# A decoder layer on eight cores: its opening loads in seven transfers instead of twelve

## The chip, the cores and the metric

The kernel runs on all eight cores of one Trainium2 chip. Each core has a TensorE (PE) for matrix products, a VectorE (DVE), a ScalarE (ACT), a GpSimd (POOL), a SyncE (SP) that here only issues transfers, and 16 DMA engines that carry them. The time is the device time of the slowest of the eight cores, in microseconds, as the median of several executions.

## The reference

One decoder layer on 512 tokens of width 1024, float32: two token mixers side by side, then cross-attention over 256 memory tokens, then a gated feed-forward network.

```python
h = rms_norm(x, g_mix[l])
proj = h @ w_in[l]
c_q, c_kv, k_r, sb_q, sb_k, sb_v, gate_a, gate_b = jnp.split(proj, split_points, axis=-1)
...
o_a = blocked_attend(mla_block, q_a, k_a, v_a)
o_b = blocked_attend(stick_breaking_block, sb_q, sb_k, sb_v)
merged = (jax.nn.sigmoid(gate_a + b_gate[l, 0]) * (o_a @ w_a_proj[l])
          + jax.nn.sigmoid(gate_b + b_gate[l, 1]) * (o_b @ w_b_proj[l]))
x = x + merged @ w_o[l]
...
x = x + xo @ w_xo[l]
hf = rms_norm(x, g_ffn[l])
x = x + (jax.nn.silu(hf @ w_gate[l]) * (hf @ w_up[l])) @ w_down[l]
return rms_norm(x, g_final)
```

## The kernel before

Each core owns 64 of the 512 tokens and makes the final output of those alone. What all tokens are needed for (keys and values of the two mixers, keys and values of the memory) every core computes in full. Nothing passes between the cores. Every core reads all weights, 68.5 MB, so the program is one long stream of weight transfers, and TensorE works through them as they come.

The weights come as 67 units of up to 1 MB (`UNITS`), laid out in memory in the order in which they are used. A unit goes to a place in SBUF, its slot (`SLOT`, 23 of them), and can be issued once the earlier user of that slot is done; SP waits for `unit_done` (a semaphore that TensorE raises behind each unit) or for another sign that the place is free. SP issues in program order, so one waiting issue holds all that follow.

The opening is the product of all tokens with the first half of the value columns (`VC` = 336 columns), summed over eight k tiles of 128 features. Its inputs are x, transposed, in eight k tiles of 128x512 (256 KB each), and the units 0 and 1 ("va"), which hold 336 columns for k 0 to 3 and for k 4 to 7 (168 KB per k tile). For float32 precision each operand is split in a high and a low part. For each k the engines do this:

- ACT, in this order: `h_hi` from `x_t` (line 784), `x_sq` from `x_t` (line 786, not for k = 0), `w_hi` from `w_raw` (line 776).
- DVE, in this order: `h_lo` (line 1005, which waits for ACT's `h_hi` and `x_sq` of that k), `w_lo` (line 991, waits for `w_hi`), and an addition of squares (line 997).
- PE: `values`, twelve matmuls of 128x336 (lines 358 to 360), once `w_lo` and `h_lo` of that k are there. `values(0, True)` takes k 0 to 3 and `values(1, True)` k 4 to 7. Line 458 comes behind them.

All engines run in program order. `X_CHUNKS` says which k tiles of x travel in one transfer, and `V_PIECES` the same for the two value units; each transfer has a semaphore of its own (`x_in`, `va_in`, and `raw_in` for the last piece of a unit), which is full when the whole transfer has landed. `x_chunk` issues one from line 327, `va_piece` from line 332, `unit` from line 323. Behind the opening SP issues `xo` (the core's own 64 tokens of x), then the units from `U_SBK1` on, which is one of 1 MB.

Of the kernel before, what the change touches and what calls it, by code (L numbers as in the profile page):

```python
# [70 lines left out]
PIECES = (4, 4, 2, 1, 1, 2, 1, 2, 1, 1)  # L71
WARM = 13

X_CHUNKS = ((0, 1), (1, 2), (2, 3), (3, 4), (4, 6), (6, 8))
X_CHUNK = [c for c, (k0, k1) in enumerate(X_CHUNKS) for _ in range(k0, k1)]
V_PIECES = (((0, 1), (1, 2), (2, 3), (3, 4)), ((0, 2), (2, 4)))

HI_SLOT = (0, 1, 0, 1, 0, 0, 0, 0, 0, 0)

# [9 lines left out]
def build(nc, x, xo, mem, small, ukv, stream, out):  # L89
    with ExitStack() as ctx:  # L90
# [18 lines left out]
        def sem(name):  # L109
            return ctx.enter_context(nc.semaphore(name))  # L110
# [100 lines left out]
        raw_in = [sem(f"raw_in{s}") for s in range(SLOTS)]  # L211
        x_in = [sem(f"x_in{c}") for c in range(len(X_CHUNKS))]
        va_in = [[sem(f"va_in{s}{p}") for p in range(len(V_PIECES[s]) - 1)] for s in range(2)]
        warm_ok, last_in = sem("warm_ok"), sem("last_in")
# [77 lines left out]
        @block.sync  # L292
        def _(sp_q):
            def unit(u):

                if SLOT[u] in SLOT[:u]:
                    sp_q.wait_ge(unit_done, max(v for v in range(u) if SLOT[v] == SLOT[u]) + 1)
                elif SLOT[u] == S_HIGH:
                    sp_q.wait_ge(unit_done, U_VB + 1)
                elif SLOT[u] in (S_HH, S_HH + 1):  # L300
                    sp_q.wait_ge(unit_done, U_SBK2 + 1)
                elif SLOT[u] in (S_C, S_C + 1):
                    sp_q.wait_ge(s_min_ok, PAIRS)
                elif SLOT[u] == S_H:
                    sp_q.wait_ge(unit_done, U_XK)
                elif SLOT[u] == S_B:
                    sp_q.wait_ge(z_mm, 2)
                elif SLOT[u] == S_Q:
                    sp_q.wait_ge(uv_mm, 1)
                    sp_q.wait_ge(z_ok, PAIRS)  # L310
                elif SLOT[u] == S_A:
                    sp_q.wait_ge(a_t_mm, PAIRS)
                elif SLOT[u] in (S_P, S_V):
                    sp_q.wait_ge(pvb_mm, 2)
                elif SLOT[u] in (S_HI, S_MEM):
                    sp_q.wait_ge(unit_done, U_XV2 + 1)
                c = UNITS[u][1]
                if u == U_END - 1:
                    for i, done in enumerate((last_in, raw_in[SLOT[u]])):
                        part = stream[OFFS[u] + i * P * c // 2:OFFS[u] + (i + 1) * P * c // 2]  # L320
                        sp_q.dma_start(w_raw[SLOT[u]][:, i * c // 2:(i + 1) * c // 2], part.rearrange("(p c) -> p c", p=P)).then_inc(done, 16)
                    return
                sp_q.dma_start(w_raw[SLOT[u]][:, 0:c], stream[OFFS[u]:OFFS[u + 1]].rearrange("(p c) -> p c", p=P)).then_inc(raw_in[SLOT[u]], 16)

            def x_chunk(c):
                k0, k1 = X_CHUNKS[c]
                sp_q.dma_start(x_t[:, k0:k1, :], x[P * k0 * S:P * k1 * S].rearrange("(p k n) -> p k n", p=P, n=S)).then_inc(x_in[c], 16)

            def va_piece(s, p):
                k0, k1 = V_PIECES[s][p]  # L330
                done = va_in[s][p] if p < len(va_in[s]) else raw_in[s]
                sp_q.dma_start(w_raw[s][:, k0 * VC:k1 * VC],
                               stream[OFFS[s] + P * k0 * VC:OFFS[s] + P * k1 * VC].rearrange("(p c) -> p c", p=P)).then_inc(done, 16)

            for k in range(4):
                x_chunk(k)
                va_piece(0, k)
            for n in range(2):
                x_chunk(4 + n)
                va_piece(1, n)  # L340
            sp_q.dma_start(xo_t[:, :, :], xo).then_inc(xo_in, 16)
            unit(U_SBK1)
            unit(U_CQ)
            for u in [*range(U_VB, U_G), U_G + 1, U_G + 2, U_G, *range(U_G + 3, U_END)]:
                unit(u)

                if u == U_SBQ:
                    sp_q.dma_start(w_kv[:, :], ukv).then_inc(ukv_in, 16)
                    sp_q.dma_start(mem_t[:, :, :], mem).then_inc(mem_in, 16)
            for i in range(2):  # L350
                sp_q.wait_ge(y_ok, i + 1)
                sp_q.dma_start(out[:, i * 256:(i + 1) * 256], y_t[:, i * 256:(i + 1) * 256]).then_inc(y_out, 16)
            sp_q.wait_ge(y_out, 32)
# [401 lines left out]
        def _(act):  # L755
# [10 lines left out]
            def split_hi(s, piece=0):  # L766
                u = SPLIT[s]
                if s < 2 and piece < V_PIECES[s][-1][0]:
                    act.wait_ge(va_in[s][[k0 <= piece < k1 for k0, k1 in V_PIECES[s]].index(True)], 16)
                else:  # L770
# [567 lines left out]
```

## Time and profile before

| | before |
|---|---|
| median of 3 executions | 233.47 us (232.63 to 250.21) |
| the profiled execution | 233.4 us |
| its span, from the first to the last instruction, slowest core (core 4) | 231.4 us |
| spans of the other cores | 226.8 to 230.8 us |
| busy: PE, DVE, ACT, POOL | 219.9, 118.1, 78.1, 17.9 us |
| bytes moved, mean rate | 73.01 MB, 316 GB/s |

The span is 2.0 us shorter than the time of the same execution. PE is busy for 95% of the span by a model of its pipelined matmuls. The DMA engines are busy for 90% or more in 36 of the page's 40 slices; they are below that in the first, the thirteenth and the last two. All times within the trace are microseconds from the first instruction, on core 4 where no other core is named. The transfers of the opening carry 3392 KB in all (2048 KB of x and 1344 KB of weights), counted in units of 1024 bytes as in the rows on issues.

### The profile page before, as it was taken

The numbers are of one execution on the slowest core, as the hardware profiler recorded it, in microseconds if no ns is written. First come the engines' busy times: TensorE is split into PE (matmuls) and PEld (weight loads), VectorE is DVE, ScalarE is ACT, GpSimd is POOL, SyncE is SP. The second block draws the span as 40 slices with busy tenths as digits, with TensorE's granted clock in tenths as the row PEclk, the third lists the DMA queues.
The fourth block names the chain that finished last, engine by engine and source line by source line (L and its number), as shares of the span: only waits on it lengthen the run. The fifth ranks groups of instructions, "written<-read, shape, count | busy, mean of one in ns | idle before, by whom it ended". The sixth has DMA issues, their size and how long they took to land.

```text
span 231.4 us, 3456 instructions; the slowest of 8 cores (226.8 to 231.4 us)
## 1 busy us (share of the span) xinstructions
PE 219.9 (95%) x1416; PEld 147.7 (64%) x1416; DVE 118.1 (51%) x190; ACT 78.1 (34%) x150; POOL 17.9 (8%) x29
## 2 busy tenths in 40 slices
PE   8889999999999999999998999999999999999682
PEld 8779868995786353387895966874343333565461
DVE  1679769922935489987865234222351454150001
ACT  3878543406220491399504041221211101110001
POOL 2000006980001200000000000000000000000000
PEclk9999999999999999999999999999999999999999
DMA  6999999999998999999999999999999999999931
GB/s 160 255 338 331 330 352 329 345 337 324 327 334 276 280 307 344 340 353 330 337 355 337 341 338 331 357 343 327 350 296 338 331 346 353 344 347 333 342 137 45
DMA packets 12111, 73.01 MB, mean 316 GB/s; under 512 B 1472, under 2 KB 2240, under 8 KB 4160
## 3 DMA queue, kind: packets, MB, share of 16 engines
q1 hardware_dynamic: 11952, 72.75, 94.1%
q8 instruction: 11, 0.18, 0.3%
q10 hardware_dynamic: 144, 0.05, 0.2%
q14 instruction: 4, 0.03, 0.1%
HBM read 72.53 MB, written 0.26 MB: 315 GB/s over the span
## 4 chain that ended last, share of the span: by engine, by line
PE 73%; DMA 18%; DVE 2%; ACT 2%; SPq 2%; issue 1%; DVEq 0%; ACTq 0%
PE ps L385 21%; DMA w_raw<-stream 15%; PE ps L358 10%; PE ps L359 9%; PE ps L360 9%; PE ps L396 5%; DMA x_t<-x 4%; PE ps L368 2%; PE ps L427 2%; PE ps L634 2%; PE ps L724 2%; PE ps L598 1%; PE ps L567 1%; DVE w_lo L991 1%; PE ps L624 1%; PE ps L688 1%
## 5 line engine op out<-in xcount | busy, mean ns | idle before, releaser
L385 PE MATMUL ps<-w_raw,h_f 128*64 128x512 f32 (+1 forms) x192 | 39.7, 561 | 0.0
L991 DVE TENSOR_TENSOR w_lo<-w_raw,w_hi 128x336 fp32r<-128x336 f32 (+3 forms) x19 | 21.2, 1122 | 13.1 <-ACT w_hi L776 12.9
L385 PEld LDWEIGHTS ps<-w_raw,h_f 128*64 128x64 f32 x192 | 13.0, 137 | 21.3 <-issue 19.7
L724 PE MATMUL ps<-w_raw,f_t 128*64 128x256 f32 x176 | 20.3, 381 | 3.4 <-DMA w_raw<-stream 3.4
L776 ACT ACTIVATE w_hi<-w_raw 128x336 fp32r<-128x336 f32 (+3 forms) x19 | 18.4, 974 | 13.1 <-PE ps L360 12.1
L358 PE MATMUL ps<-w_hi,h_hi 128*128 128x336 f32 x64 | 21.0, 328 | 1.6 <-DVE w_lo L991 1.4
L360 PE MATMUL ps<-w_hi,h_lo 128*128 128x336 f32 x64 | 20.3, 317 | 0.0
L359 PE MATMUL ps<-w_lo,h_hi 128*128 128x336 f32 x64 | 20.2, 316 | 0.0
L724 PEld LDWEIGHTS ps<-w_raw,f_t 128*64 128x64 f32 x176 | 13.3, 137 | 10.0 <-issue 5.3
L1241 DVE TENSOR_SCALAR f_s<-f_e 128x256 f32<-128x256 f32 (+1 forms) x6 | 1.7, 283 | 27.2 <-ACT f_e L942 27.2
L385 PE MATMUL ps<-w_raw,h_own 128*64 128x512 f32 x64 | 14.2, 595 | 0.0
L358 PEld LDWEIGHTS ps<-w_hi,h_hi 128*128 128x128 f32 x64 | 12.0, 188 | 2.7 <-DVE w_lo L991 2.6
L358 PE MATMUL ps<-h_hi,w_hi 128*128 128x512 f32 x32 | 12.9, 404 | 0.0
L360 PE MATMUL ps<-h_hi,w_lo 128*128 128x512 f32 x32 | 12.5, 391 | 0.0
L359 PE MATMUL ps<-h_lo,w_hi 128*128 128x512 f32 x32 | 12.5, 390 | 0.0
L359 PEld LDWEIGHTS ps<-w_lo,h_hi 128*128 128x128 f32 x64 | 12.1, 189 | 0.0
L360 PEld LDWEIGHTS ps<-w_hi,h_lo 128*128 128x128 f32 x64 | 12.0, 188 | 0.0
L947 ACT ACTIVATE act_row<-ps,rs_f 128x512 f32<-128x512 f32 (+1 forms) x6 | 3.9, 651 | 22.4 <-PE ps L385 22.4
L1252 DVE SCALAR_TENSOR_TENSOR y_t<-ps,rs_end,gain_row 128x256 f32<-128x256 f32 x2 | 0.9, 480 | 19.3 <-ACT rs_end L761 19.3
L358 PE MATMUL ps<-mem_hi,w_hi 128*128 128x256 f32 x32 | 9.7, 303 | 0.8 <-DVE w_lo L991 0.8
L385 PEld LDWEIGHTS ps<-w_raw,h_own 128*64 128x64 f32 x64 | 4.4, 137 | 8.9 <-issue 8.9
L1242 DVE RECIPROCAL f_s<-f_s 128x256 f32<-128x256 f32 (+1 forms) x6 | 9.7, 1620 | 0.2
(227 smaller groups left out, 392.7 us busy)
## 6 DMA issues: line engine op xcount, KB each, us to landing
w_raw<-stream SPq DMA_DIRECT2D x61, 1024.0 KB, 16.3
w_raw<-stream SPq DMA_DIRECT2D x2, 672.0 KB, 17.4
x_t<-x SPq DMA_DIRECT2D x4, 256.0 KB, 5.3
x_t<-x SPq DMA_DIRECT2D x2, 512.0 KB, 9.3
mem_t<-mem SPq DMA_DIRECT2D x1, 1024.0 KB, 23.8
w_raw<-stream SPq DMA_DIRECT2D x2, 512.0 KB, 31.3
w_raw<-stream SPq DMA_DIRECT2D x1, 768.0 KB, 28.0
w_raw<-stream SPq DMA_DIRECT2D x4, 168.0 KB, 6.0
```

Of the source, the lines that this page charges most:

```text
L358: pe.matmul(acc, l_hi, r_hi, start=start, stop=False)
L359: pe.matmul(acc, l_hi, r_lo, start=False, stop=False)
L360: return pe.matmul(acc, l_lo, r_hi, start=False, stop=stop)
L368: last = pe.matmul(ps[bank][half, 0:n], acts[:, k_first + kk, :], w[:, kk * n:(kk + 1) * n], start=start and kk < 2, stop=stop and kk >= k ...
L385: last = pe.matmul(ps[bank][i * OWN:(i + 1) * OWN, 0:n], acts[:, k_first + kk, :], w[:, c:c + n], start=start and kk == 0, stop=stop and k ...
L396: last = pe.matmul(ps[bank][i * OWN:(i + 1) * OWN, 0:256], acts[:, k_first + kk, :], w[:, c:c + 256], start=start and kk == 0, stop=stop a ...
L427: last = pe.transpose(ps[bank][:, tok(k)], row[:, tok(k)], ident[:, :])
L634: last = pe.matmul(ps[bank][:, tok(i % 2)], sbv[:, t, tok(i)], stick_t[:, i, tok(t)], start=t == 0 and i % 2 == 0, stop=True, skip_group_c ...
L724: return pe.matmul(ps[5 + part][side * OWN:(side + 1) * OWN, 0:256], f_t[:, first + kk, :], w_raw[SLOT[u]][:, c:c + 256], start=False, sto ...
L776: act.activation(w_hi[HI_SLOT[s]][:, part], w_raw[SLOT[u]][:, part], ACT.Copy).then_inc(hi_ok, 1)
L991: dve.tensor_tensor(w_lo[SLOT[u]][:, part], w_raw[SLOT[u]][:, part], fl(w_hi[HI_SLOT[s]][:, part]), ALU.subtract).then_inc(lo_ok, 1)
L1242: steps.link(dve.reciprocal(s, s))
```

## The change

The twelve transfers of the opening become seven. x travels by pairs of k tiles (four transfers of 512 KB), unit 0 in two pieces of 336 KB, unit 1 whole (672 KB). The packets for one partition grow with them: 2048 to 4096 bytes for the k tiles 0 to 3 of x, 1344 to 2688 bytes for unit 0, 2688 to 5376 bytes for unit 1. The bytes in all are the same, and so is every instruction of the engines; the host lays x and the stream out by the same two tables.

```diff
-X_CHUNKS = ((0, 1), (1, 2), (2, 3), (3, 4), (4, 6), (6, 8))
+X_CHUNKS = ((0, 2), (2, 4), (4, 6), (6, 8))
 X_CHUNK = [c for c, (k0, k1) in enumerate(X_CHUNKS) for _ in range(k0, k1)]
-V_PIECES = (((0, 1), (1, 2), (2, 3), (3, 4)), ((0, 2), (2, 4)))
+V_PIECES = (((0, 2), (2, 4)), ((0, 4),))
...
-            for k in range(4):
-                x_chunk(k)
-                va_piece(0, k)
             for n in range(2):
-                x_chunk(4 + n)
-                va_piece(1, n)
+                x_chunk(n)
+                va_piece(0, n)
+            x_chunk(2)
+            va_piece(1, 0)
+            x_chunk(3)
```

On SP, at the very start of the program, the last part of the difference reads as follows (`w_raw_144` is the place of unit 0, `w_raw_146` that of unit 1):

```order
-L332 DMA w_raw_144<-stream 128x336
 L327 DMA x_t<-x 128x1024
-L332 DMA w_raw_146<-stream 128x672
+L332 DMA w_raw_144<-stream 128x672
 L327 DMA x_t<-x 128x1024
-L332 DMA w_raw_146<-stream 128x672
+L332 DMA w_raw_144<-stream 128x672
+L327 DMA x_t<-x 128x1024
+L332 DMA w_raw_146<-stream 128x1344
+L327 DMA x_t<-x 128x1024
 L341 DMA xo_t<-xo 128x512
```

The last two k tiles of x, which stood ahead of the last weights, now stand behind all of unit 1, and `xo` follows them with five issues fewer ahead of it.

On ACT the instructions keep their order and only their waits change. For k = 1 to 3 there stood before:

```order
L784 ACTIVATE h_hi<-x_t,par 128x512 [waits x_in1]
L786 ACTIVATE x_sq<-x_t 128x512
L776 ACTIVATE w_hi_131<-w_raw_144 128x336 [waits va_in01]
L784 ACTIVATE h_hi<-x_t,par 128x512 [waits x_in2]
L786 ACTIVATE x_sq<-x_t 128x512
L776 ACTIVATE w_hi_131<-w_raw_144 128x336 [waits va_in02]
L784 ACTIVATE h_hi<-x_t,par 128x512 [waits x_in3]
```

and for the same k there stands now:

```order
L784 ACTIVATE h_hi<-x_t,par 128x512 [waits x_in0]
L786 ACTIVATE x_sq<-x_t 128x512
L776 ACTIVATE w_hi_131<-w_raw_144 128x336 [waits va_in00]
L784 ACTIVATE h_hi<-x_t,par 128x512 [waits x_in1]
L786 ACTIVATE x_sq<-x_t 128x512
L776 ACTIVATE w_hi_131<-w_raw_144 128x336 [waits raw_in0]
L784 ACTIVATE h_hi<-x_t,par 128x512 [waits x_in1]
```

So k = 1 has nothing left to wait for once k = 0 has run, k = 2 waits for both weights of its pair, and k = 4 (where `va_in10` was the first half of unit 1) waits in the changed kernel for `raw_in1`, the whole of it. PE, DVE and POOL have the same instructions in the same order with the same waits.

## Rows read from the trace of the kernel before

**Rows 1.** Cores: span and mean granted TensorE clock of each core.

```profile
core 4: 231.4 us, clock 0.998
core 7: 226.8 us, clock 0.996
```

**Rows 2.** Waits, from 180 us to the end: engine and line, what for, us, times, longest.

```profile
PE ps L724 <- DMA w_raw<-stream: 3.4, 4, 1.4
```

**Rows 3.** Windows, core 4: length, busy time by engine, granted clock, DMA share, GB/s.

```profile
2.00:8.00 6.00, 5.24 (x31) 5.05 (x30) 2.24 (x4) 3.07 (x6) 0.00 (x0) 1.00 0.95 221
23.00:73.00 50.00, 50.00 (x291) 41.22 (x290) 32.39 (x60) 17.75 (x39) 13.97 (x17) 1.00 1.00 334
73.00:76.00 3.00, 3.00 (x9) 1.36 (x8) 0.69 (x1) 0.00 (x0) 1.87 (x2) 1.00 0.64 221
76.00:200.00 124.00, 122.65 (x800) 70.35 (x798) 64.51 (x94) 41.65 (x75) 0.69 (x1) 1.00 1.00 336
```

**Rows 4.** The same windows view of 73 to 76 us, cores 0 and 1.

```profile
73.00:76.00 3.00, 3.00 (x8) 1.15 (x7) 0.69 (x1) 0.00 (x0) 2.12 (x2) 1.00 0.47 158
73.00:76.00 3.00, 3.00 (x11) 1.26 (x13) 0.03 (x1) 0.00 (x0) 2.56 (x2) 1.00 0.89 292
```

**Rows 5.** Waits of SP's own queue between 72 and 75 us.

```profile
SPq L323 <- PE ps L360: 12.9, 1, 12.9
```

**Rows 6.** Timeline, ACT: start, us, engine, line, op, operands, idle before and releaser.

```profile
5.45 0.47 ACT L776 ACTIVATE w_hi<-w_raw 128x336 fp32r<-128x336 f32 x1
6.27 0.72 ACT L784 ACTIVATE h_hi<-x_t,par 128x512 fp32r<-128x512 f32 x1 [0.36 <-DMA x_t<-x]
7.72 0.49 ACT L776 ACTIVATE w_hi<-w_raw 128x336 fp32r<-128x336 f32 x1 [0.20 <-DMA w_raw<-stream]
12.14 0.48 ACT L776 ACTIVATE w_hi<-w_raw 128x336 fp32r<-128x336 f32 x1 [0.51 <-DMA w_raw<-stream]
13.39 0.72 ACT L784 ACTIVATE h_hi<-x_t,par 128x512 fp32r<-128x512 f32 x1 [0.76 <-DMA x_t<-x]
```

**Rows 7.** Timeline, SP's queue: the issues of two late pieces of the opening.

```profile
5.19 0.43 SPq L332 DMA_DIRECT2D w_raw<-stream  x1
5.67 0.85 SPq L327 DMA_DIRECT2D x_t<-x  x1
```

**Rows 8.** DMA issues of those two moments: count, KB, us from issue to landing.

```profile
w_raw<-stream SPq DMA_DIRECT2D x1, 336.0 KB, 9.1
x_t<-x SPq DMA_DIRECT2D x1, 512.0 KB, 10.0
```

**Rows 9.** Timeline, PE: first matmuls of k 0, 2, 3, 4, and what follows k 7.

```profile
6.88 0.42 PE L358 MATMUL ps<-w_hi,h_hi 128*128 128x336 f32 x1 [0.76 <-DVE w_lo L991]
11.10 0.42 PE L358 MATMUL ps<-w_hi,h_hi 128*128 128x336 f32 x1
13.22 0.42 PE L358 MATMUL ps<-w_hi,h_hi 128*128 128x336 f32 x1
15.99 0.42 PE L358 MATMUL ps<-w_hi,h_hi 128*128 128x336 f32 x1 [0.65 <-DVE w_lo L991]
23.48 0.95 PE L458 MATMUL ps<-ones,x_sq 128*128 128x1 f32 x8
```

**Rows 10.** Timeline, DVE and ACT: k 4 and k 5, the same instruction twice.

```profile
14.76 0.75 DVE L1005 SCALAR_TENSOR_TENSOR h_lo<-x_t,par,h_hi 128x512 fp32r<-128x512 f32 x1 [1.00 <-ACT x_sq L786]
16.57 0.75 DVE L1005 SCALAR_TENSOR_TENSOR h_lo<-x_t,par,h_hi 128x512 fp32r<-128x512 f32 x1
14.54 0.47 ACT L776 ACTIVATE w_hi<-w_raw 128x336 fp32r<-128x336 f32 x1
16.04 0.47 ACT L776 ACTIVATE w_hi<-w_raw 128x336 fp32r<-128x336 f32 x1
```

**Rows 11.** DMA packets in 2 to 8, 8 to 14 and 20 to 30 us.

```profile
DMA packets 979, 1.33 MB, mean 221 GB/s; under 512 B 233, under 2 KB 592, under 8 KB 979
DMA packets 728, 1.81 MB, mean 301 GB/s; under 512 B 78, under 2 KB 231, under 8 KB 728
DMA packets 576, 3.28 MB, mean 328 GB/s; under 512 B 63, under 2 KB 63, under 8 KB 371
```

## The prediction

> **What bounds the kernel now.** I read the cores first, to know whose trace counts: core 4 is the slowest, at full clock [rows 1]. Next came the waits at the end. In the last products (line 724) PE waits 3.4 us for weights [rows 2]; there the stream of transfers, not PE, sets the end. The question for a change at the start is therefore whether a stream that runs earlier at 10 us is still earlier at 220 us.
>
> The windows answer it. The DMA engines are full from 23 to 73 us and from 76 to 200 us, at 334 and 336 GB/s, but from 73 to 76 us their share is 0.64, at 221 GB/s [rows 3]: 3 x 0.36 = 1.1 us of idle DMA. Other cores show it too, with a share of 0.47 on core 0 and 0.89 on core 1, 1.6 and 0.3 us [rows 4]. The cause stands in SP's waits: its issue there had waited 12.9 us for PE's line 360 [rows 5], because the slots were still in use. The queue had run dry. What follows 73 us starts when PE frees the slots, not when the earlier transfers landed. So the end hangs on **when PE gets there**, and a stream that is ahead before 73 us only stands idle for longer. PE in turn is busy for 50.00 of the 50 us from 23 to 73 us [rows 3], with no wait for a transfer, so its time at 73 us is its time at the end of the opening plus fixed work.
>
> That leaves one number: when the opening's products end, now 23.48 us, the start of line 458 [rows 9].
>
> **The pace of the opening.** From k = 4 on PE never waits: (23.48 - 15.99) / 4 = 1.87 us for one k [rows 9]. DVE needs 16.57 - 14.76 = 1.81 us for one k, ACT 16.04 - 14.54 = 1.50 us [rows 10]. All three could keep step at 1.87 us from k = 0 if the data were there. Eight k at that pace are 14.96 us, so the products would end as now if PE began at 8.52 us and never waited. It begins at 6.88 us [rows 9], and loses the lead of 1.64 us to late data before k = 4. Hence the deadlines that leave the end where it is: k = 0 by 8.52, k = 2 by 12.26, k = 4 by 16.00, k = 6 by 19.74 us. From the start of `w_hi` to PE's first matmul of the same k it takes 13.22 - 12.14 = 1.08 us [rows 6, 9].
>
> **What the change removes.** Five issues, of 0.43 to 0.85 us each on SP [rows 7]. They lie beside the transfers already queued: the piece issued at 5.19 us lands 9.1 us later [rows 8], so no DMA engine waits for an issue there, and I count nothing. Packets: 256 fewer for x, 256 for unit 0, 128 for unit 1, and 16 small ones for each of five transfers, 720 in all. Their price is not in the trace alone, so I bound it. Sixteen engines at a share near 1 spend 96 x 0.95 / 979 = 93 ns on a packet of 1360 bytes (2 to 8 us), 96 / 728 = 132 ns on one of 2490 (8 to 14 us), 160 / 576 = 278 ns on one of 5690 (20 to 30 us) [rows 3, 11]. The first two give about 50 ns that don't depend on size, the last two about 20. So 720 x 20 to 50 / 16 = 0.9 to 2.3 us less work for the DMA engines. It could also be nearly nothing, if the 221 GB/s of the start is slow for another reason than packet size.
>
> **What the change adds.** The first operands come in larger pieces. Count the KB that have to land. Today x and weights of k 0 and 1 (848 KB) are in at 7.7 us, those of k 0 to 3 (1696 KB) at 12.1, x of k 4 and 5 (2208 KB) at 13.4 [rows 6]; 2544 KB are in at 5.19 + 9.1 = 14.3 and 3056 KB at 5.67 + 10.0 = 15.7 us [rows 7, 8]. In the changed kernel k = 0 needs 848 KB (it needed 424, and began `w_hi` at 5.45 [rows 6]), k = 2 needs 1696 KB, and k = 4 needs 2208 + 672 = 2880 KB, which today's curve reaches at 15.2 us.
>
> *Slow bound*: the bytes land as today. k = 0: 7.7 + 1.1 = 8.8. k = 2: 12.14 + 1.08 = 13.22, while PE is ready at 8.8 + 3.74 = 12.5. k = 4: 15.2 + 1.1 = 16.3, PE ready at 13.22 + 3.74 = 16.96, no wait. The last x, 3392 KB, is in by about 16.6 at the same pace; from `h_hi` to PE it takes 15.99 - 13.39 = 2.6 us [rows 6, 9], so k = 6 could begin at 19.2 and PE comes at 20.7. End: 13.22 + 6 x 1.87 = 24.44, or **+0.96 us**.
>
> *Fast bound*: what moves at 221 GB/s from 2 to 8 us moves at 301 instead, and what moves at 301 at 336 [rows 3, 11]. That is 5.7 x (1 - 221/301) = 1.5 us earlier for 848 KB (6.2), 1.6 + 0.4 = 2.0 for 1696 KB (10.1), 2.2 for 2880 KB (13.0). k = 0 at 7.3, k = 2 at 11.2 (PE ready at 11.0), k = 4 ready. End 11.2 + 11.22 = 22.4, or **-1.1 us**.
>
> I take the middle, which has the transfers up to 1.1 us earlier: between no relief and the fast bound, it is nearest to the lower price of the packets, 0.9 us. 848 KB at 6.95, so k = 0 at 8.05; 1696 KB at 11.1, so k = 2 at 12.2 (PE ready at 11.8); 2880 KB at 14.1, so k = 4 could begin at 15.2 and PE comes at 15.9. End 12.2 + 11.22 = 23.4: **-0.1 us**. A start that is 1.2 us later and a stall of 0.4 at k = 2 take the place of today's waits ahead of k = 1 to 4.
>
> In program order ACT's wait for the first weights holds `h_hi` and `x_sq` of k = 1, and DVE's `h_lo` behind them; from k = 1 on nothing of the pair is missing, and 1.50 and 1.81 us are under PE's 1.87, so that costs nothing. If PE did not cover it, it would cost at most one DVE turn, 1.81 us. `xo` and the units behind it move up in the queue and are not awaited now [rows 3].
>
> The Trainium skill has a rule that speaks against the change: a transfer's semaphore tells that data is there only at its full count of 16, and nothing of which bytes are in before ("DMA: Bandwidth & Descriptors", section "Why a DMA increments its semaphore by 16 and not by 1"). By it the half of a piece that has landed is of no use, as in the slow bound; the trace agrees so far that `w_hi` starts at 7.72 us with the last byte of its piece [rows 6].
>
> Sum on the profiled execution: 233.4 - 0.1 = **233.3 us**. That execution is 0.07 us from the median of 233.47, so no correction.
>
> **The rivals.** *A, the stream's lead reaches the end.* PE's 3.4 us of waits at line 724 [rows 2] are room for it, and the DMA work saved is up to 2.3 us. Against it stands the dry queue at 73 to 76 us [rows 3, 4]. It needs a core whose queue does not run dry; core 1 with 0.3 us of idle comes nearest, and core 4, which sets the time, has 1.1. Time: 233.4 - 2.1 = 231.3 us (the rate of 2 to 8 us lifted to 336: 6 x (1 - 221/336) = 2.1).
> By the page on DMA of the Trainium skill (section "Measured (HBM→SBUF, 128 partitions, SWDGE, issued from GpSimd)") transfers should be batched to 1 MiB for 75% of peak, as smaller ones move at a lower rate; that is a reason for this rival, and its figures were taken on another path than SP's; no run here shows it yet.
>
> *B, slower: the pair's weights come late.* The mechanism is the slow bound: packets are not what slows the start, 848 KB still take until 7.7 us, and `w_hi` of k = 2 waits for both pieces of k 0 to 3. It decides as soon as 1696 KB land after 12.26 - 1.08 = 11.2 us. For it: the rate of 2 to 8 us is low even for its packet size, 93 ns against 20 + 1.36 x 46 = 83 by the line through the later rows. Time: 233.4 + 1.0 = 234.4 us.
>
> *C, the fast bound holds and passes through PE.* Slots at 73 us are freed 1.1 us earlier, and everything behind shifts: 232.3 us.
>
> **How the numbers follow.** The forecast (the opening ends within 0.5 us of 23.5) gets 0.45, B 0.25, C 0.15, A 0.10, and 0.05 is for something else. The likeliest gives 233.3 us, alone 232.8 to 233.9. With B and C and 0.5 us of scatter between executions the range is 231.8 to 234.9; A stays outside. Over 2% (about what a measurement of this kernel can tell from no change) is 4.7 us, twice the largest term in either direction: faster 0.01, slower 0.02, within 0.97.
>
> **What would show it.** Right: PE's first matmul at 7.3 to 8.8 us, k = 1 at once behind k = 0, one wait ahead of k = 2, none ahead of k = 4, line 458 near 23.4, a DMA share from 73 to 76 us lower than 0.64, and still some 3 us of waits at line 724. A is right if that share does not fall and the waits at line 724 shrink. B is right if the rate in 2 to 8 us is still near 221 GB/s. The prediction is wrong if PE waits for transfers anywhere from 23 to 200 us, or if line 458 is outside 22.4 to 24.4.

## The result and the profile after

The changed kernel is slower: 1.0041 times the kernel before, with a 95% interval of 1.0025 to 1.0056 (over all 22 executions of each the medians are 233.87 us and 233.82 us). Disturbed executions, 2 of the 22 after and 10 of the 22 before, nearly all at about 250 us, are left out of the ratio; without them the medians are 233.83 and 232.69 us. By the ratio the change costs 1.0 us. It is within 2%, but clear of the measurement, and the forecast was no change (233.3 us, -0.1). Its size is that of rival B.

The profiled execution took 233.85 us. First its cores: span and mean granted clock of each (for before, [rows 1]).

```profile
core 0: 232.0 us, clock 0.991
core 1: 227.2 us, clock 0.997
core 2: 226.1 us, clock 0.998
core 3: 230.9 us, clock 0.988
core 4: 228.4 us, clock 1.000
core 5: 231.8 us, clock 0.983
core 6: 227.3 us, clock 1.000
core 7: 231.0 us, clock 0.988
```

Take the cores two by two, 0 and 1, 2 and 3, 4 and 5, 6 and 7. In each couple one core is at 226 to 228 us and the other at 231 to 232, and the later one has the lower clock. This is no accident of one execution. Over the 20 compared executions of the changed kernel the two spans of a couple differ by 3.5 us on average, and by over 2 us in 78 of 80 cases; which of the two is late changes from one execution to the next. For the kernel before the difference averages 1.6 us in 22 executions of a later job, whose chip takes 233.3 us for it, and 1.6 to 2.3 us over all jobs below. The spans of two partners run against each other (correlations of -0.81, -0.86, -0.86 and -0.63 over the 20), those of cores 1 and 2 or 3 and 4 do not (-0.02, -0.04). In the two later jobs that ran both kernels side by side on one chip (e10 and e13 below), the later partner is at 233.1 and 233.3 us on average (before 232.7 and 232.6), the earlier at 230.0 and 229.8 (before 231.1 and 230.8). So the mean core even gains a little, 0.2 to 0.4 us. The time is that of the slowest core: what the late cores lose counts, and what the early ones win does not.

The packets are 720 fewer than before (12111), as counted. From the page:

```profile
DMA packets 11391, 73.01 MB, mean 315 GB/s; under 512 B 1392, under 2 KB 1648, under 8 KB 3440
```

How late is late? For core 0, the issues at 0.74 us (x and `par`) and at 1.18 us (the first weights), with KB and the us from issue to landing:

```profile
x_t<-x SPq DMA_DIRECT2D x1, 512.0 KB, 6.1
par<-small ACTq DMA_DIRECT2D x1, 48.5 KB, 6.3
w_raw<-stream SPq DMA_DIRECT2D x1, 336.0 KB, 6.6
```

So the first 848 KB are in at 1.18 + 6.6 = 7.8 us here, and at 7.7, 8.1 and 8.4 on the other late cores (3, 5, 7), no earlier than on core 4 of the kernel before (7.7, [rows 6]). On the early cores they are in at 6.2 to 7.3 us. From 2 to 8 us the early cores move 266 to 285 GB/s, the late ones 226 to 234; before, all eight were at 221 to 238. Cores 0 (late) and 1 (early), columns as [rows 3]:

```profile
2.00:8.00 6.00, 4.64 (x24) 4.45 (x22) 0.77 (x2) 1.34 (x3) 0.00 (x0) 1.00 0.87 228
2.00:8.00 6.00, 3.58 (x24) 3.39 (x22) 1.67 (x3) 1.91 (x4) 0.00 (x0) 1.00 0.91 271
```

Now PE: the first value product and what follows the last, cores 0 and 5 (late) and 2 (early), as [rows 9].

```profile
9.14 0.42 PE L358 MATMUL ps<-w_hi,h_hi 128*128 128x336 f32 x1 [2.51 <-DVE w_lo L991]
25.60 0.95 PE L458 MATMUL ps<-ones,x_sq 128*128 128x1 f32 x8
...
9.44 0.65 PE L358 MATMUL ps<-w_hi,h_hi 128*128 128x336 f32 x1 [3.21 <-DVE w_lo L991]
27.09 0.95 PE L458 MATMUL ps<-ones,x_sq 128*128 128x1 f32 x8
...
7.67 0.42 PE L358 MATMUL ps<-w_hi,h_hi 128*128 128x336 f32 x1 [0.70 <-DVE w_lo L991]
22.60 0.95 PE L458 MATMUL ps<-ones,x_sq 128*128 128x1 f32 x8
```

Core 2 starts at 7.67 and ends 14.93 us later, which is the pace of the prediction (14.96), without another wait. Core 0 starts at 9.14 us and has no wait behind it either, but takes 16.46 us; core 5 takes 17.65. The windows from 10 to 14 us tell why, cores 0, 3, 5 and 7, then core 1:

```profile
10.00:14.00 4.00, 4.00 (x19) 4.00 (x18) 3.21 (x7) 3.88 (x8) 0.00 (x0) 0.63 0.99 318
10.00:14.00 4.00, 4.00 (x18) 4.00 (x18) 3.26 (x7) 3.50 (x7) 0.00 (x0) 0.57 1.03 296
10.00:14.00 4.00, 4.00 (x16) 4.00 (x15) 3.58 (x7) 3.80 (x9) 0.00 (x0) 0.50 1.00 318
10.00:14.00 4.00, 4.00 (x18) 4.00 (x17) 3.40 (x6) 3.66 (x9) 0.00 (x0) 0.57 0.99 307
10.00:14.00 4.00, 4.00 (x27) 3.96 (x27) 3.63 (x7) 3.73 (x8) 0.00 (x0) 1.00 0.95 281
```

PE is busy throughout in all five, but on the late cores its granted clock is 0.50 to 0.63 of full, that is at or near the lower of its two levels, 1.2 GHz, for most of these 4 us, and 16 to 19 matmuls are done instead of 27. In the kernel before all eight cores have 1.00 here. Ahead of it stands the idle time in the brackets above: PE had run out of its warming products and stood still for 1.8 to 3.2 us on the late cores. (Core 1 stood still for 2.76 us and kept its clock, so the length of the gap alone does not decide.)

Last, the dry queue ([rows 3]). Partners 4 (early) and 5 (late), from 73 to 76 and from 76 to 80 us, last column GB/s:

```profile
73.00:76.00 3.00, 3.00 (x9) 1.18 (x7) 0.69 (x1) 0.00 (x0) 2.09 (x2) 1.00 0.61 191
76.00:80.00 4.00, 4.00 (x22) 1.23 (x22) 2.35 (x7) 1.56 (x5) 0.47 (x1) 1.00 1.00 420
...
73.00:76.00 3.00, 3.00 (x15) 2.49 (x14) 3.00 (x8) 0.00 (x0) 0.00 (x0) 1.00 0.96 404
76.00:80.00 4.00, 4.00 (x13) 2.27 (x13) 0.83 (x2) 0.00 (x0) 1.76 (x2) 1.00 0.10 29
```

Both queues run dry, but not together: while one stands nearly idle, its partner moves 404 or 420 GB/s instead of some 335. By the Trainium skill ("HBM Reference", section "Specifications (TRN2)") the two cores of a pair share the bandwidth of their part of the memory, and a core streaming alone gets more than its share; the 404 to 420 GB/s and the opposed spans of partners agree with that.

And the waits at the last products ([rows 2], 3.4 us) on cores 0 and 5 (late) and 1 (early):

```profile
PE ps L724 <- DMA w_raw<-stream: 2.3, 3, 1.3
...
PE ps L724 <- DMA w_raw<-stream: 0.5, 1, 0.5
...
PE ps L724 <- DMA w_raw<-stream: 0.2, 1, 0.2
```

Over all eight cores they average 0.8 us, against 2.2 in the profile before.

### The profile page after: what moved, and what is told of

It reads as the page before. It is cut to its first block, busy times and chain, and to the rows that moved or that the text cites. A ratio compares the mean times of both kernels' runs of the same rounds, so it can differ in the third digit from the quotient of the medians.

```text
span 232.0 us, 3451 instructions; the slowest of 8 cores (226.1 to 232.0 us)
## 1 busy us (share of the span) xinstructions
PE 220.8 (95%) x1416; PEld 149.8 (65%) x1416; DVE 119.6 (52%) x190; ACT 77.7 (33%) x150; POOL 17.9 (8%) x29
## 4 chain that ended last, share of the span: by engine, by line
PE 76%; DMA 17%; DVE 2%; ACT 2%; issue 0%; DVEq 0%; ACTq 0%
PE ps L385 20%; DMA w_raw<-stream 15%; PE ps L358 11%; PE ps L359 11%; PE ps L360 11%; PE ps L396 5%; DMA par<-small 3%; PE ps L368 2%; PE ps L427 2%; PE ps L634 2%; PE ps L724 2%; PE ps L598 1%; PE ps L567 1%; DVE w_lo L991 1%; PE ps L624 1%; PE ps L688 1%
## 5 line engine op out<-in xcount | busy, mean ns | idle before, releaser
L360 PE MATMUL ps<-w_hi,h_lo 128*128 128x336 f32 x64 | 20.9, 327 | 0.0
L359 PE MATMUL ps<-w_lo,h_hi 128*128 128x336 f32 x64 | 20.9, 327 | 0.0
L358 PEld LDWEIGHTS ps<-w_hi,h_hi 128*128 128x128 f32 x64 | 12.6, 197 | 2.7 <-DVE w_lo L991 2.7
L359 PEld LDWEIGHTS ps<-w_lo,h_hi 128*128 128x128 f32 x64 | 12.7, 198 | 0.0
L360 PEld LDWEIGHTS ps<-w_hi,h_lo 128*128 128x128 f32 x64 | 12.6, 197 | 0.0
L947 ACT ACTIVATE act_row<-ps,rs_f 128x512 f32<-128x512 f32 (+1 forms) x6 | 3.9, 651 | 22.4 <-PE ps L385 22.4
## 6 DMA issues: line engine op xcount, KB each, us to landing
mem_t<-mem SPq DMA_DIRECT2D x1, 1024.0 KB, 26.7
```

The costliest lines, as they stand in the source:

```text
L358: pe.matmul(acc, l_hi, r_hi, start=start, stop=False)
L359: pe.matmul(acc, l_hi, r_lo, start=False, stop=False)
L360: return pe.matmul(acc, l_lo, r_hi, start=False, stop=stop)
```

## The experiments

Three questions: is it the late first pair, the clock, or the pass to the end; is it the size of a transfer or that of its packets; and which half of the change. The jobs ran on three chips, on which the kernel before takes 233.3 us (e1 to e4), 236.2 (e5 to e8) and 235.8 or 235.4 (e9 to e12, e13 to e16, one chip in two jobs). Ratios are against the kernel before on the same chip, with 95% intervals. "Opening ends" is the start of the last group of the opening (line 458), in one profiled execution. e7 has no ratio and stands in the text alone.

| run | ratio | mean span difference of partners, us | opening ends, eight cores, us |
|---|---|---|---|
| before | 1 | 1.6 (e1 to e4), 2.3 (e5 to e8), 1.6 (e9 to e12), 1.8 (e13 to e16) | 22.6 to 23.5 |
| changed kernel, first comparison | 1.0041 (1.0025 to 1.0056) | 3.5 | 22.6 to 23.4 and 25.3 to 27.1 |
| e1 changed, 20 warming products | 1.0013 (0.9983 to 1.0042) | 2.9 | 22.3 to 24.4 |
| e2 before, 26 warming products | 1.0049 (1.0019 to 1.0080) | 1.9 | 23.2 to 24.6 |
| e3 before, 7 warming products | 1.0039 (1.0011 to 1.0067) | 1.9 | 22.4 to 24.0 |
| e4 fine first pair | 1.0014 (0.9983 to 1.0045) | 1.6 | 23.2 to 24.0 |
| e5 coarse first pair only | 0.9985 (0.9949 to 1.0021) | 3.2 | 22.1 to 27.4 |
| e6 x by pairs only | 1.0004 (0.9959 to 1.0049) | 3.0 | 22.4 to 26.9 |
| e8 changed, `par` first | 1.0030 (0.9987 to 1.0072) | 3.1 | 25.1 to 28.5 |
| e9 seven transfers, small packets | 1.0113 (1.0036 to 1.0190) | 3.2 | 25.3 to 27.0 |
| e10 changed kernel | 1.0003 (0.9962 to 1.0045) | 3.2 | 22.9 to 27.0 |
| e11 as e1 | 1.0001 (0.9968 to 1.0035) | 2.5 | 22.5 to 24.5 |
| e12 as e5 | 1.0050 (1.0009 to 1.0091) | 3.3 | 22.2 to 27.6 |
| e13 changed kernel | 1.0062 (1.0022 to 1.0102) | 3.5 | 22.4 to 27.6 |
| e14 as e1 | 1.0024 (0.9999 to 1.0050) | 2.7 | 22.5 to 26.3 |
| e15 before, 20 warming products | 1.0009 (0.9984 to 1.0034) | 1.5 | 22.9 to 24.1 |
| e16 small packets, 22 warming products | 1.0038 (1.0010 to 1.0065) | 2.3 | 23.7 to 25.6 |

The unaltered changed kernel has 1.0041, 1.0003 and 1.0062 in its three jobs, the last two on one chip. So its cost is between nothing and 0.6%, and differences between runs of a few tenths of a per cent have to be read with their intervals.

**The clock: e1, e11, e14 (and e3, e16).** The ones-products ahead of the opening keep PE busy until data is there. e1 has more of them.

```diff
-WARM = 13
+WARM = 20
```

> The changed kernel with 20 instead of 13 ones-products ahead of the first value products (0.39 us each, so PE is fed until about 8.8 instead of 6.5 us). In the changed kernel four cores (0, 3, 5, 7) leave PE idle for 1.8 to 3.2 us ahead of the first value product, and just these four are granted a share of 0.50 to 0.63 of the clock from 10 to 14 us and end the opening at 25.3 to 27.1 us. Clock theory: the idle gap costs these cores their clock; with the gap filled all cores stay at 1.00 in 10 to 14 us, the opening ends at 24.4 us at the latest, and the time falls by 0.5 to 1.5 us against the changed kernel, to 232.4 to 233.4. Data theory (late first pair, the clock is a side matter): the opening's end moves by under 0.3 us on the slow cores and the time stays within 0.3 us of the changed kernel.

Measured: 1.0013. The gap on the latest core (7) is still 2.06 us, and every core keeps its clock. Core 7, its first product, the end of its opening, and its window of 10 to 14 us:

```profile
9.48 0.42 PE L358 MATMUL ps<-w_hi,h_hi 128*128 128x336 f32 x1 [2.06 <-DVE w_lo L991]
24.42 0.95 PE L458 MATMUL ps<-ones,x_sq 128*128 128x1 f32 x8
```
```profile
10.00:14.00 4.00, 4.00 (x28) 3.97 (x27) 3.49 (x6) 3.59 (x9) 0.00 (x0) 1.00 1.03 293
```

It starts as late as core 7 of the changed kernel (9.49) and ends its opening at 24.42 instead of 25.96 us. The partners still differ by 2.9 us: the late first pair is still there. So it is shown that the idle PE ahead of the opening is what brings the fall of the clock, and that the fall costs 1.5 us of the opening on cores 0, 3 and 7 and 2.7 on core 5. What that is worth in the time took three tries:

> The changed kernel with 20 ones-products again, now beside the changed kernel itself on one chip. Clock theory: 0.4 to 1.0 us below it (first measured against before alone: 1.0013 where the changed kernel has 1.0041). Data theory: the same as the changed kernel within 0.3 us.

> The changed kernel with 20 ones-products, third time, beside the changed kernel on one chip. Clock theory, with what runs so far say of its size: the slow cores end the opening at 24.0 to 24.5 instead of 25.3 to 27.1 us, and the time is 0.3 to 1.0 us below the changed kernel. If the clock's loss is taken up by the waits at the last products: within 0.3 us of it.

Beside the changed kernel on one chip, e11 took back nothing (1.0001 against 1.0003) and e14 0.9 us (1.0024 against 1.0062), though core 4 of e14 lost its clock nevertheless. With e1 the gains are 0.28, 0.02 and 0.38%, 0.5 us on average; every single one is within its interval, so a gain in time is likely but not shown. e3 takes warming products away from the kernel before instead (7 for 13).

> The kernel before with 7 instead of 13 ones-products: the transfers are untouched, PE stands idle from 3.8 us to its first value product near 6.9 us. Clock theory: an idle gap of some 3 us brings the granted clock down to about half in the next microseconds, on all cores; since early products wait for data anyway, part is hidden, and the opening ends 0.5 to 1.5 us later, the time 0.3 to 1.5 us longer. Data theory: the clock stays at 1.00, opening and time as before within 0.3 us.

PE stands idle for 1.6 to 2.6 us there and one core of eight lost its clock (0.68 from 6 to 10 us). The time is 0.9 us longer, more than the openings of that profile explain (0.2 us later on average), so part of it stays open. Whether the filler costs something by itself is asked by e15, the kernel before with 20.

> The kernel before with 20 ones-products. Its first products are ready at 6.9 us, PE is then free at about 7.5 us, which is ahead of the 8.5 us from which the end of the opening would move. If the opening has the slack that the prediction worked out (8 k tiles at 1.87 us to 23.5 us): the opening ends within 0.3 us of before and the time within 0.3 us. If the early lead of PE is worth something: 0.5 to 1 us longer.

1.0009 (0.9984 to 1.0034): no difference that can be measured, with openings that end at 22.9 to 24.1 us.

**How much of a delay reaches the end: e2.** The kernel before with `WARM = 26`.

> The kernel before with 26 instead of 13 ones-products, which start the value products at about 11.2 us on all cores alike, with no idle PE ahead of them, and end the opening near 26.2 instead of 23.2 us. It tests what a delay of the opening is worth at the end. Theory that it passes whole, as the prediction had it: the time is 2.7 to 3.0 us longer than before. Rival, that PE's waits of 3.4 us at line 724 take it up: within 0.5 us of before.

The warming products turned out cheaper than 0.39 us each, so the opening is late by less than expected: on average it ends at 24.1 instead of 23.1 us. The time is 1.0049 times that of before, 1.1 us, with an interval from 0.4 to 1.9 us. A delay of 1.0 us that all cores share costs 1.1 us: as far as this can tell it passes whole, and PE's waits for weights at line 724 do not take it up (2.4 us on average over the cores, 2.2 before).

**Size of a transfer or of a packet: e9, e16.** The seven transfers stay, the memory is laid out so that their packets are those of before.

```diff
-                sp_q.dma_start(x_t[:, k0:k1, :], x[P * k0 * S:P * k1 * S].rearrange("(p k n) -> p k n", p=P, n=S)).then_inc(x_in[c], 16)
+                order = "(k p n) -> p k n" if k0 < 4 else "(p k n) -> p k n"
+                sp_q.dma_start(x_t[:, k0:k1, :], x[P * k0 * S:P * k1 * S].rearrange(order, p=P, n=S)).then_inc(x_in[c], 16)
...
+                run = VC * (s + 1)
```

> The changed kernel with its seven transfers, but with memory laid out so that each packet has the size of before (x of k 0 to 3 in packets of 2048 bytes, unit 0 in 1344, unit 1 in 2688). It tells the size of a transfer from the size of a packet. Packet theory: larger packets make one core of each pair (0 and 1, 2 and 3, ...) move 266 to 285 GB/s from 2 to 8 us and leave the other at 226 to 234; with small packets all eight move 221 to 240, the first pair is in at 7.0 to 8.0 us on all, PE starts at 8.1 to 9.1 us, the spans of a pair differ by under 2 us, the time is 0.2 to 1 us above before. Amount theory: seven transfers split the pairs whatever their packets, the span difference stays above 3 us and the time at 0.7 to 1.3 us above before.

Neither theory alone. The partners differ by 3.2 us, and from 2 to 8 us the early ones move 227 to 239 GB/s and the late ones 194 to 205, so the split comes with the larger transfers and not with the packets. The time is 1.0113, the worst of all. Beside the changed kernel on the same chip (e10) both partners are slower: the early ones have their first pair at 7.7 to 8.0 us instead of 6.7 to 6.9, the late ones at 8.4 to 9.4 instead of 8.3 to 8.9, and all eight lose their clock. So for the transfers the larger packets of the change are a gain. e16 is the same with 22 warming products.

> The seven transfers in small packets (2.6 us slower than before on its chip, with all eight cores at half clock for a while after an idle gap of 2.4 to 4.9 us) with 22 instead of 13 ones-products. Clock theory: no core loses its clock, and 1 to 2 of the 2.6 us come back. Data theory: it stays 2 to 2.6 us above before.

Core 2 of e9 and of e16, window of 10 to 14 us:

```profile
10.00:14.00 4.00, 3.42 (x13) 3.42 (x14) 2.73 (x5) 3.44 (x7) 0.00 (x0) 0.63 1.01 313
```
```profile
10.00:14.00 4.00, 4.00 (x28) 3.98 (x27) 3.44 (x8) 3.09 (x7) 0.00 (x0) 1.00 0.98 303
```

All eight cores keep their clock, and 1.0113 becomes 1.0038 on the same chip: 1.8 of 2.7 us come back. It is the largest step of this kind, but the two intervals (1.0036 to 1.0190, 1.0010 to 1.0065) still overlap. With filler in both, the small packets (e16, 1.0038) are within the interval of the large ones (e14, 1.0024): what the packets are worth in time when the clock is kept is not shown. The partners of e16 still move 229 to 240 and 198 to 210 GB/s from 2 to 8 us, but their spans differ by 2.3 us only, so part of the 3.2 us was the clock's.

**Which half: e4, e5, e12.** e4 splits the first pair again and leaves the rest coarse; e5 has the first pair coarse and the rest as before.

```diff
-X_CHUNKS = ((0, 2), (2, 4), (4, 6), (6, 8))
+X_CHUNKS = ((0, 1), (1, 2), (2, 4), (4, 6), (6, 8))
...
-V_PIECES = (((0, 2), (2, 4)), ((0, 4),))
+V_PIECES = (((0, 1), (1, 2), (2, 4)), ((0, 4),))
```

> The changed kernel with its first pair split again: x of k 0, weights of k 0, x of k 1, weights of k 1, then the coarse pieces as changed (nine transfers). If the late first pair is the whole loss, and the larger packets behind it help, PE starts at about 6.9 us as before on all cores, no core loses its clock, and the time is 0 to 1 us below before. If the larger packets behind the first pair are what makes one core of two fall back, the cores still split into fast (226 to 228 us) and slow (230 to 232) and the time is as with the changed kernel, 0.5 to 1 us above before.

With a fine first pair the split is gone: a mean difference of 1.6 us, all cores at 222 to 238 GB/s from 2 to 8 us, no clock lost, the opening's end at 23.2 to 24.0 us. The gain that was hoped for from the coarse rest is not there: 1.0014.

> The other half of the change: the first pair of k tiles in two coarse transfers (x of k 0 and 1, weights of k 0 and 1) as changed, all behind it as before (ten transfers). If the coarse first pair is the whole loss: one core of two gets its first pair by 7.3 us and the other not before 7.7, the two cores of a pair differ by 3 us or more in span as with the changed kernel (1.6 us in the kernel before), clocks fall below 0.993 on the late ones, and the time is 0.7 to 1.3 us above before. If the later coarse pieces have a part in it, it is within 0.4 us of before.

> The half of the change with only the first pair coarse, again, beside the whole change on one chip. If the first pair is all that matters: the same time as the changed kernel within 0.3 us. If the later, coarser pieces cost too: at least 0.4 us below the changed kernel; if they help: at least 0.4 us above it.

With only the first pair coarse, split and clock are as in the changed kernel, at both tries (late cores end the opening at 25.4 to 27.6 us). Of the time the two tries say different things, 0.9985 and 1.0050, and beside the changed kernel (e10, 1.0003) e12 is within its interval. So the opening is settled by the first pair; how the time divides is not.

**x, weights and `par`: e6, e7, e8.** e6 and e7 make only x or only the weights coarser.

> The kernel before with only x by pairs of k tiles (packets of 4096 bytes for k 0 to 3), the weights in six pieces as before. k 0 now needs 512 + 168 = 680 KB instead of 424. If packet size makes one core of a pair win and the other lose, the pairs split as in the changed kernel (span difference 3 us), with the slow core's first product near 8.3 us and the time 0.2 to 1 us above before. If the split needs both x and weights in larger packets, the pairs stay within 2 us, and the time is within 0.4 us of before.

> The kernel before with only the value weights in larger pieces (k 0 and 1, k 2 and 3, then unit 1 whole), x in six transfers as before, and both x of a pair ahead of its weights. k 0 needs all 848 KB, as in the changed kernel, but with packets of 2048 bytes for x. Packet theory: no split of the pairs; 848 KB are in at 7.0 to 8.0 us as before, so PE starts at 8.1 to 9.1 us on all cores, after an idle gap of 1.5 to 2.6 us in which some cores lose their clock; the time is 0.3 to 1.5 us above before. Amount theory (only the KB ahead of the first product count): exactly the picture of the changed kernel, with fast and slow cores.

e6 splits the partners (3.0 us, 2.3 before on that chip) with x alone, at no measurable cost in time there. e7 left too few executions to compare, so it has no ratio; in its profile all eight openings end at 24.6 to 26.7 us, and all eight clocks fall (0.50 to 0.83 from 10 to 14 us). But its partners are not split as those of e6 are: from 2 to 8 us e7 has 222 to 243 GB/s on all cores, e6 247 to 258 on one partner and 214 to 223 on the other. Cores 0 and 1 of e6, then of e7:

```profile
2.00:8.00 6.00, 4.28 (x28) 4.09 (x27) 2.19 (x4) 3.06 (x6) 0.00 (x0) 1.00 0.90 257
2.00:8.00 6.00, 3.82 (x24) 3.63 (x22) 0.96 (x2) 1.43 (x3) 0.00 (x0) 0.99 0.90 219
...
2.00:8.00 6.00, 4.59 (x24) 4.40 (x22) 1.53 (x3) 1.77 (x4) 0.00 (x0) 1.00 0.97 243
2.00:8.00 6.00, 4.13 (x24) 3.94 (x22) 1.44 (x2) 1.52 (x3) 0.00 (x0) 1.00 0.94 234
```

So it is the 512 KB transfer of x at the very start that goes with the split; weights in pieces of 336 KB alone do not bring it. This rests on one profile of each. And in e7 the clock falls on all eight cores without a split, behind idle gaps of 1.9 to 3.0 us.

> The changed kernel with the small table of gains (par, 48.5 KB in packets of 388 bytes) issued by SP ahead of x, instead of by ACT beside it. In the changed kernel par lands at 4.5 to 5.5 us on the four fast cores and 5.9 to 6.6 us after its issue on the four slow ones (3.4 to 4.3 us in the kernel before), and ACT's first instruction waits for it last. Par theory: its lateness is what delays the opening; with par in by 4 us, the first product of the slow cores moves from 8.8 to 9.5 us to 8.3 or earlier, and the time falls by 0.5 to 1 us against the changed kernel. Data theory: on the slow cores x and the weights of the first pair land as late as par (6.8 and 7.8 us on core 0), so the first product and the time stay within 0.3 us of the changed kernel.

```diff
+            sp_q.dma_start(par[:, :], small).then_inc(small_in, 16)
             for n in range(2):
                 x_chunk(n)
...
-            act.dma_start(par[:, :], small).then_inc(small_in, 16)
```

The `par` theory falls: `par` is in by 3.2 us, but the first products come at 8.6 to 10.8 us, later than in the changed kernel, all clocks fall, and the time is 1.0030. In the changed kernel x lands as late as `par` (6.8 and 7.0 us on core 0), so `par` alone holds nothing up.

No version is faster than the kernel before by more than its interval.

## Why the prediction was wrong, point by point

- **What bounds the kernel: right where all cores are late alike, too strong for the single core.** e2 shows a shared delay passing (1.0 us of opening, 1.1 us of time). A core that is late alone does not pass its delay whole: the late cores of the changed kernel end their opening 2.9 us later than the average core before (26.0 against 23.1), and their span is 2.0 us longer (231.4 against 229.4). The early cores end their opening as before (23.2 us) and their span is 2.1 us shorter (227.3), without PE having been earlier. The waits at line 724 shrink on both, to 1.4 and 0.3 us on average from 2.2. That partners whose queues are idle at different moments leave each other bandwidth would explain both; it is argued from the windows at 73 to 80 us and not tested.
- **Rival A's signs came, its time did not.** The share from 73 to 76 us did not fall (0.48 to 0.96 over the cores, 0.47 to 0.89 before; 0.68 on the slowest core, 0.64 before), and the waits at line 724 shrank. These were to show A. On the early cores its outcome is there, at about its size, 2.1 us; the time, set by the late ones, is 1.0 us longer and not 2.1 shorter. So the signs could not tell A from a shift between partners. Of the signs of being wrong one came as well: line 458 stands at 25.3 to 27.1 us on the late cores, outside 22.4 to 24.4.
- **The pace: right.** 14.96 us for eight k from the first product, and 14.93 on core 2; 9.48 + 14.96 = 24.44 against 24.42 on core 7 of e1. One core of eight (6) waited ahead of k = 4, for 0.74 us.
- **Packets: right in number (720), and they help the first transfers**, as e9 shows from the other side. Behind the first pair no gain in time is seen (e4, 1.0014).
- **The step that failed is "I take the middle".** Slow and fast bound were made for one core and then averaged, to 6.95 us for the first 848 KB and -0.1 us for the opening. The runs show both bounds at once, on the two partners: 6.2 to 7.3 us on one, 7.7 to 8.4 on the other. Averaged over the cores it is 7.35 us. The time is that of the slowest of eight, and with a late core in nearly every couple of every execution the slow bound, +0.96 us, is the one that the opening follows: 24.42 us on the latest core of e1, where the clock is kept, against 24.44. That they meet so closely is in part luck, as the bound has a start at 8.8 us and a wait ahead of k = 2, and that core a start at 9.48 us and no wait.
- **The term that was missing is the clock.** The text noted that PE would start 1.2 us later and priced the idle gap at its length. In the changed kernel the gap of 1.8 to 3.2 us brought the granted clock of every late core to 0.50 to 0.63 for most of 4 us, and their openings ended at 25.3 to 27.1 instead of 23.8 to 24.5 us.
- **Rival B had the size, 1.0 us, and half of the mechanism.** The first 848 KB did take until 7.7 us and more on the late cores. Its second half did not happen: behind its first product no late core waited ahead of k = 2. The late openings went beyond its bound by the clock, and less of that reached the end than it supposed. That the sum is again 1.0 us is luck.

Open stays why a larger first transfer makes one partner early and the other late, why the same split costs 0.6% in one job and nothing in another (e13, e10), and how the 1.0 us divides; by e1, e11 and e14 about half is the clock, with an uncertainty as large as that half.

## What to carry to other kernels

When a time is that of the slowest of several cores, a cost between two bounds is not to be averaged: ask whether both bounds can occur at once on different cores, and take the worse. A later first operand can cost more than its lateness if TensorE stands idle until it comes; look at what keeps it busy in that gap, and at the granted clock behind it. And a sign that is to tell two theories apart has to be thought through on every core: here the signs of rival A came without its time.

## What the runs showed of the hardware that was not expected

Two partner cores (0 and 1, 2 and 3, and so on) behave as if they shared what they can load. In the changed kernel a core moved 420 GB/s for 4 us while its partner moved 29, against some 335 with both at work. With first transfers of 512 KB one of the two had its first 848 KB 0.5 to 2.0 us ahead of the other; with 256 KB (before, e4) all eight moved 221 to 238 GB/s from 2 to 8 us and none was ahead. The granted clock fell after idle gaps of 1.84 us (core 3) to 3.2 us, and did not after 2.76 us (core 1), 2.06 us (core 7 of e1) and 3.15 us (core 4 of e6).
